# Hybrid attention and recurrence layer on eight cores: token tiles summed before they are turned, and turned between the key blocks

## The edit

The two parts of each token tile are added on VectorE into `hsum`, half a tile (four channel blocks) at a time, and the sum is turned once (48 transposes). ScalarE copies the turned sum as the high part, and VectorE subtracts for the low part. Tiles 2, 3, 0 and 1 stand behind key blocks 7, 8, 9 and 10; tiles 4 and 5 behind block 11, with the last `key_norm` between them. `ATh` is copied in key steps 9 to 11 and lies over other buffers, `ATl` is subtracted on VectorE in place of GpSimd, `hk` has another order of its dimensions, and the loads of `gH`, `gv` and `i` go to other buffers with other waits.

```diff
+HK_AFTER = {7: 2, 8: 3, 9: 0, 10: 1}
+HK_HALVES = [(t, half) for t in (*HK_AFTER.values(), 4, 5) for half in range(2)]
...
-        if i % 2 == 1 and i > 1:
+        if i % 2 == 1 and 1 < i < KBLOCKS - 1:
             products(1)
         if 2 <= i < 2 + LEVELS + 1:
             steps.append(("intra", i - 2))
+        if i in HK_AFTER:
+            steps += [("hk", HK_AFTER[i], 0), ("hk", HK_AFTER[i], 1)]
+    steps += [("own", "gH", 3), ("hk", 4, 0), ("hk", 4, 1), ("kT", KBLOCKS - 2), ("hk", 5, 0), ("hk", 5, 1),
+              ("kT", KBLOCKS - 1)]
...
-             ("k", 2): 1, ("gA", 3): 2, ("k", 3): 1}
-LATE = {("i", 3): MORE, ("v", 0): SCANS, ("wbh", 0): KEYS, ("wbh", 1): TOPS}
+             ("k", 2): 1, ("gA", 3): 2, ("k", 3): 1, ("gH", 0): 0, ("gH", 1): 1, ("gH", 2): 0, ("gH", 3): 0,
+             ("gv", 0): SCANS, ("gv", 1): KEYS, ("gv", 2): 0, ("gv", 3): SCANS, ("i", 0): KEYS, ("i", 1): 0,
+             ("i", 2): SCANS}
+LATE = {("i", 3): MORE, ("v", 0): 1, ("wbh", 0): 2, ("wbh", 1): TOPS}
...
+        hsum = [place("hsum0", [P, KB // 2, P], offset=PROD), place("hsum1", [P, KB // 2, P], offset=YAT)]
...
-        hk = place("hk", [P, KB, 2, TILES, P], F32R, offset=X)
+        hk = place("hk", [P, TILES, 2, KB, P], F32R, offset=X)
...
-        ATh = place("ATh", [P, TILES, HO], F32R, offset=scans)
+        ATh = place("ATh", [P, TILES, HO], F32R, offset=WRAW + 8192)
...
+                if UNITS[n] == ("gv", 0):
+                    sp.wait_ge(kn_ready, KBLOCKS)
+                elif UNITS[n] == ("gv", 1):
+                    sp.wait_ge(kT_ready, KBLOCKS)
...
+            def turn_tokens(t, half):
+
+                n = hk_number(t, half)
+                pe.wait_ge(hsum_ready, n + 1)
+                if n >= 2:
+                    pe.wait_ge(hkl_copied, n - 1)
+                elif n == 1:
+                    pe.wait_ge(gates_taken, 1)
+                for k in range(KB // 2):
+                    last = nc.tensor.transpose(ps[hk_bank(n)][:, k * P:(k + 1) * P], hsum[n % 2][:, k, :], ident)
+                last.then_inc(hk_ready, 1)
...
-            for i in range(2 * TILES):
-                t, part = divmod(i, 2)
-                b = hk_bank(i)
-                if i >= 3:
-
-                    pe.wait_ge(hkl_copied if (i - 3) % 2 else hkh_copied, (i - 3) // 2 + 1)
-                for k in range(KB):
-                    src = hT[:, k, part, t * P:(t + 1) * P].bitcast(F32)
-                    last = nc.tensor.transpose(two(b)[:, k * P:(k + 1) * P], src, ident)
-                last.then_inc(hk_ready, 1)
-                if i in (5, 9):
-                    key_transposes(10 + (i == 9))
...
             pe.wait_ge(kT_copied, KBLOCKS)
-            pe.wait_ge(hkh_copied, TILES)
-            pe.wait_ge(hkl_copied, TILES - 1)
+            pe.wait_ge(hkl_copied, 2 * TILES)
             scores(0)
-            pe.wait_ge(hkl_copied, TILES)
             pe.wait_ge(ATl_ready, TILES // 2)
...
+            def hkh_copy(t, half):
+                n = hk_number(t, half)
+                act.wait_ge(hk_ready, n + 1)
+                f(hk_half(t, half, 0), ps[hk_bank(n)].rearrange("p (k t) -> p k t", t=P), ACT.Copy
+                  ).then_inc(hkh_copied, 1)
...
+                    if at[0] >= KBLOCKS - 3:
+                        ATh_copy(at[0] - KBLOCKS + 3)
...
+            def ATl_part(i):
+                dve.wait_ge(ATh_ready, i + 1)
+                at = slice(2 * i, 2 * i + 2)
+                v.tensor_tensor(ATl[:, at, :], AT[:, at, :], ATh[:, at, :].bitcast(F32),
+                                ALU.subtract).then_inc(ATl_ready, 1)
+
+            def token_sum(n):
+
+                t, half = HK_HALVES[n]
+                if n >= 2:
+                    dve.wait_ge(hk_ready, n - 1)
+                v.tensor_tensor(hsum[n % 2][:], h_half(t, half, 0).bitcast(F32), h_half(t, half, 1).bitcast(F32),
+                                ALU.add).then_inc(hsum_ready, 1)
+
+            def hkl_copy(t, half):
+                n = hk_number(t, half)
+                dve.wait_ge(hkh_copied, n + 1)
+                v.tensor_tensor(hk_half(t, half, 1), ps[hk_bank(n)].rearrange("p (k t) -> p k t", t=P),
+                                hk_half(t, half, 0).bitcast(F32), ALU.subtract).then_inc(hkl_copied, 1)
...
                     next_lo("k", *at)
+                    if at[0] >= KBLOCKS - 3:
+                        ATl_part(at[0] - KBLOCKS + 3)
                 elif what == "intra":
                     intra_pick(*at)
+                    if at[0] == 4:
+                        token_sum(0)
+                        token_sum(1)
+                elif what == "hk":
+                    if at == [5, 0]:
+                        key_norm(KBLOCKS - 1)
+                    hkl_copy(*at)
+                    n = hk_number(*at)
+                    if at[1] == 1 and n + 2 < len(HK_HALVES):
+                        token_sum(n + 1)
+                        token_sum(n + 2)
...
-            for i in range(TILES // 2):
-                pool.wait_ge(ATh_ready, i + 1)
-                at = slice(2 * i, 2 * i + 2)
-                g.tensor_tensor(ATl[:, at, :], AT[:, at, :], ATh[:, at, :].bitcast(F32),
-                                ALU.subtract).then_inc(ATl_ready, 1)
```

More of the change, by code:

```diff
@@ L215, in hybrid_layer @@
         masks = place("masks", [P, LEVELS + 1, TOK], I32)
+        WRAW = top[0]
         wraw = [place(f"wraw{i}", [P, KB, UC]) for i in range(RING)]
@@ L223, in hybrid_layer @@
         yHT = place("yHT", [P, HO], offset=QBD)
+        YAT = top[0]
         yAT = place("yAT", [P, HO])
+        hsum = [place("hsum0", [P, KB // 2, P], offset=PROD), place("hsum1", [P, KB // 2, P], offset=YAT)]
         hq = place("hq", [P, HO])
@@ L366, in hybrid_layer @@
         ATh_ready, ATl_ready = sem("ATh_ready"), sem("ATl_ready")
-        hk_ready, hkh_copied, hkl_copied = sem("hk_ready"), sem("hkh_copied"), sem("hkl_copied")
+        hsum_ready, hk_ready, hkh_copied, hkl_copied = (sem("hsum_ready"), sem("hk_ready"), sem("hkh_copied"),
+                                                        sem("hkl_copied"))
         sum_ready, sum_copied = sem("sum_ready"), sem("sum_copied")
@@ L442, in half_columns, with hk_bank, hk_number, hk_half @@
             return slice(i * HO // 2, (i + 1) * HO // 2)
-        def hk_bank(i):
-            return 2 * ((i + 1) % 3)
+        def hk_bank(n):
+            return (7, 3)[n % 2]
+        def hk_number(t, half):
+            return HK_HALVES.index((t, half))
+        def hk_half(t, half, part):
+            return hk[:, t, part, half * KB // 2:(half + 1) * KB // 2, :]
+        def h_half(t, half, part):
+            return hT[:, half * KB // 2:(half + 1) * KB // 2, part, t * P:(t + 1) * P]
         def tile_rows(a):
@@ L788, in _ @@
                     intra(*at)
+                elif what == "hk":
+                    turn_tokens(*at)
                 elif what == "qss":
@@ L820, in token_sums @@
                         between()
-                    last = mm3(ps[n % 2], hk[:, d, 0, t, :], hk[:, d, 1, t, :], wt_h[:, t, :], wt_l[:, t, :],
+                    last = mm3(ps[n % 2], hk[:, t, 0, d, :], hk[:, t, 1, d, :], wt_h[:, t, :], wt_l[:, t, :],
                                t == 0, t == TILES - 1)
@@ L1169, in kT_copy, with ATh_copy @@
                   ps[6].rearrange("p (h t) -> p h t", h=2), ACT.Copy).then_inc(kT_copied, 1)
+            def ATh_copy(i):
+                if i == 0:
+                    act.wait_ge(intra_used, LEVELS + 1)
+                    released(act, index("gH", 1))
+                at = slice(2 * i, 2 * i + 2)
+                f(ATh[:, at, :], AT[:, at, :], ACT.Copy).then_inc(ATh_ready, 1)
+            def hkh_copy(t, half):
[3 more added lines that the diff above has]
+                  ).then_inc(hkh_copied, 1)
             for what, *at in STEPS:
@@ L1181, in _ @@
                 elif what == "own":
-                    if at[1] == 3:
+                    if at[1] == 3 and at[0] != "gH":
                         finish(at[0])
@@ L1198, in _ @@
                     kT_copy(*at)
+                    if at[0] == KBLOCKS - 2:
+                        finish("gH")
                 elif what == "intra" and at[0] < LEVELS:
                     mix(at[0] + 1)
+                elif what == "hk":
+                    hkh_copy(*at)
                 elif what == "qss":
@@ L1203, in _ @@
                     f(qroot[:], ps[5], ACT.Sqrt, scale=1.0 / DH, bias=epsv[:, 0:1]).then_inc(qroot_ready, 1)
[L1205 to L1220, removed]
             def softmax_exp(h):
@@ L1571, in _ @@
                     v.tensor_tensor(qrope[:], by_head(qsin[:]), by_head(qcos[:]), ALU.add).then_inc(qrope_ready, 1)
[L1572 to L1577, removed]
             def softmax_max(h):
```

## The program it belongs to

```python
h  = _rms(x, norm_gain) * (1 + scale) + shift        # latent tokens; hc for the context in the same way
k  = rope(_qk_heads(h @ W_k, k_norm_gain))           # keys of all tokens; v, i likewise linear in h
o_a = (softmax(q1 k1^T) - lam * softmax(q2 k2^T)) @ v
o_h = hgrn2_bidir(q, f, b, i)                        # recurrence, in scores AT times i
y  = (g_a * (ya @ w_ba) + g_h * (yh @ w_bh)) @ w_o   # ya, yh: normed o_a, o_h times SiLU paths
out = x + gate * y
```

## The kernel as it stood

| | us |
|---|---|
| median of 3 runs (lowest to highest) | 436.48 (435.63 to 437.91) |
| profiled execution | 438.12 |
| its span on the slowest core, the one shown | 436.5 |
| PE busy | 416.2 (95%) |
| DVE busy | 218.9 (50%) |
| ACT busy | 150.7 (35%) |
| POOL busy | 70.9 (16%) |

### One profiled run, no edit

One profiled execution on the slowest core, in us unless ns is written; L12 is line 12 of the kernel. 1 busy time (PEld: TensorE's weight loads), 2 busy tenths in 40 slices (PEclk: granted clock), 3 DMA queues, 4 the chain that ended last, 5 costly groups with the idle time before them and its releaser, 6 DMA issues.

```text
span 436.5 us, 7679 instructions; the slowest of 8 cores (430.2 to 436.5 us)
## 1 busy us (share of the span) xinstructions
PE 416.2 (95%) x2808; PEld 319.9 (73%) x2808; DVE 218.9 (50%) x443; ACT 150.7 (35%) x278; POOL 70.9 (16%) x89
## 2 busy tenths in 40 slices
PE   6897999999997999999999999999999999999997
PEld 6764777458854885787888988897777787886644
DVE  1456368816724696667277555437578842100022
ACT  2754353313212430242155342215745562210110
POOL 0111110000000110010158856242600000100010
PEclk9998999999998999999999999999999999999999
DMA  7999982998057305800705522023022339945493
GB/s 193 323 334 345 321 290 98 292 327 296 0 194 242 145 0 193 288 2 11 280 1 195 194 98 98 0 98 98 0 98 98 104 122 312 374 176 188 130 359 120
DMA packets 12804, 76.75 MB, mean 176 GB/s; under 512 B 1376, under 2 KB 2016, under 8 KB 5088
## 3 DMA queue, kind: packets, MB, share of 16 engines
q1 hardware_dynamic: 12768, 76.27, 50.8%
HBM read 76.00 MB, written 0.26 MB: 175 GB/s over the span
## 4 chain that ended last, share of the span: by engine, by line
PE 72%; DVE 10%; DMA 9%; issue 5%; ACT 2%; SPq 1%; DVEq 0%; POOL 0%; ACTq 0%; POOLq 0%
PE PS L499 17%; PE PS L500 16%; PE PS L501 16%; PE PS L506 10%; DMA wraw_side<-w_units 5%; PE PS L863 3%; DMA wraw<-w_units 2%; DVE gacc L1347 2%; DMA wraw_side<-w_f 1%; PE PS L558 1%; DVE cum L1448 1%; PE PS L833 1%; PE PS L750 1%; PE PS L764 1%; PE PS L843 1%
## 5 line engine op out<-in xcount | busy, mean ns | idle before, releaser
L499 PE MATMUL PS<-hT,wgate 128*128 128x512 f32 (+1 forms) x192 | 71.1, 370 | 3.3 <-DVE wgate L1322 1.6
L500 PE MATMUL PS<-hT,wgate 128*128 128x512 f32 (+1 forms) x192 | 68.5, 357 | 0.0
L501 PE MATMUL PS<-hT,wgate 128*128 128x512 f32 (+1 forms) x192 | 68.4, 356 | 0.0
L499 PE MATMUL PS<-wkey,hT 128*128 128x256 f32 x192 | 55.5, 289 | 0.0
L501 PE MATMUL PS<-wkey,hT 128*128 128x256 f32 x192 | 54.4, 283 | 0.0
L500 PE MATMUL PS<-wkey,hT 128*128 128x256 f32 x192 | 54.3, 283 | 0.0
L499 PEld LDWEIGHTS PS<-hT,wgate 128*128 128x128 f32 x192 | 36.6, 191 | 13.9 <-issue 8.8
L500 PEld LDWEIGHTS PS<-hT,wgate 128*128 128x128 f32 x192 | 36.6, 191 | 5.3 <-issue 0.5
L501 PEld LDWEIGHTS PS<-hT,wgate 128*128 128x128 f32 x192 | 36.5, 190 | 5.3
L499 PEld LDWEIGHTS PS<-wkey,hT 128*128 128x128 f32 x192 | 36.8, 191 | 3.3 <-issue 2.8
L500 PEld LDWEIGHTS PS<-wkey,hT 128*128 128x128 f32 x192 | 36.8, 192 | 0.0
(11 more groups left out here) (242 smaller groups left out, 772.9 us busy)
## 6 DMA issues: line engine op xcount, KB each, us to landing
wraw<-w_units SPq DMA_DIRECT2D x34, 1024.0 KB, 6.8
wraw_side<-w_units SPq DMA_DIRECT2D x12, 1024.0 KB, 12.0
wraw_summed<-w_units SPq DMA_DIRECT2D x4, 1024.0 KB, 12.5
wraw<-w_f SPq DMA_DIRECT2D x7, 512.0 KB, 12.2
xt<-tokens SPq DMA_DIRECT2D x3, 1024.0 KB, 10.5
wraw_more<-w_units SPq DMA_DIRECT2D x3, 1024.0 KB, 13.7
wraw_top<-w_units SPq DMA_DIRECT2D x3, 1024.0 KB, 14.3
wraw_side<-w_b SPq DMA_DIRECT2D x6, 512.0 KB, 7.8
```

Of the source, the lines that this page charges most:

```text
L499: mm(dst, xh, yh, start=first, stop=False)
L500: mm(dst, xh, yl, start=False, stop=False)
L501: return mm(dst, xl, yh, start=False, stop=last)
```

## Expected

TensorE bounded the stretch before, VectorE the closing stage after: 294.0 + 7.6 + 7.6 + 2.8 = 312.0 us to the first scores, against 312.16 before. With nothing shorter behind up to the softmax, 436.8 us, range 433.6 to 439.8.

## Timing with the edit

The edit cost 0.6% of the run time.

The changed kernel is slower, by 0.6%: its ratio to the kernel before is 1.006, with a 95% interval of 1.0038 to 1.0082 over 20 runs of each; disturbed runs are left out of ratios but not of the medians (440.62 and 436.49 us), so the ratio is the number to go by. The ratio puts the changed kernel at 436.49 x 1.006 = 439.1 us. The profiled execution took 436.97 us, its span 435.3 us.

The account below looks back on a forecast made before the run.

Parts of the forecast that it names:

- TensorE saves 48 of 96 transposes: Behind the last key block: halving TensorE's transposes gains 6 us on TensorE alone, some 7 us with the waits between.
- Thirty-two transposes behind key blocks 7 to 10: In the key stage: these transposes, part of the 48 that remain, push every later block back, 0.95 us a tile.
- VectorE becomes the limit: Closing stage: VectorE's sums, differences and ATl parts set the pace, 7.6 us for step 10 and another 7.6 for step 11.
- The last term: Behind step 11, ahead of the first scores: last norm 1.5 us and two differences 1.3 on VectorE, 2.8 us.
- the first scores start when they did before: End of the closing stage: scores may start at 312.0 us against 312.16 before; TensorE's gain becomes waiting for VectorE.
- The clock holds in the likeliest case: Closing stage: no fall of TensorE's granted clock counted in the 436.8 us; chance of within 0.5% is 0.48.
- the strongest way to the slower side: Closing stage: TensorE's idle pieces lower the granted clock, costing about 2 us, 439 us; slower by over 0.5% has chance 0.26.
- The later gate-vector load: Behind the first scores: the load lands about when its first sum wants it; nothing ahead of the softmax gets shorter.

## Looking back

### Why the prediction held for the stage, in part by luck, and gave the clock too little weight

**The main cause.** The forecast was 436.8 us, in a range of 433.6 to 439.8, and the kernel took 439.1, near the upper end. The change leaves TensorE idle for most of 5 us in the closing stage, the stretch from the last key matmul to the first scores (busy 1.09 of 5 us, against 4.92 before), and the granted clock falls to 0.50, 1.2 GHz. With sixteen unused matmuls put into those gaps and nothing else altered, the clock stayed at 1.00 and the kernel took 1.0003 and 1.0004 of the time before, where the changed kernel took 1.0060 and 1.0052. These ratios put the clock at about 0.5%, 2.1 to 2.5 us. The interval of the filled kernel (0.9974 to 1.0032) lies just clear of that of the changed one over 20 runs (1.0038 to 1.0082), though it overlaps the wider one measured beside it (1.0022 to 1.0082), and the second filled interval (0.9970 to 1.0039) touches both. The traces are clearer: with the gaps filled, first scores to end took 124.7 to 125.5 us on all eight cores, twice; unfilled, 126.4 to 127.9 on fourteen of sixteen cores, and 124.8 on the two where the clock came back before the scores.

**TensorE saves 48 of 96 transposes, some 7 us with the waits.** Right in kind. Of this, 3.5 us showed between the last key matmul and the first scores, 16.8 down to 13.3 us.

**Thirty-two transposes behind key blocks 7 to 10 push the later blocks back, 0.95 us a tile, 3.8 in all.** Nearly right; the key stage grew from 90.7 to 94.0 us on every core, 0.8 us a tile.

**In the closing stage VectorE becomes the limit, with 7.6 us for each of steps 10 and 11 and 2.8 behind.** Right in its mechanism. The trace shows 7.29 us for step 10 (290.37 to 297.66) and 7.28 for step 11 (to 304.94). It was shown by taking the subtractions of ATl, the low part of the scan weights, off VectorE, with the gaps filled: 12.8 us from the last key matmul to the scores became 11.4, and the kernel went from 1.0004 to 0.9964. The last term had the path wrong. It let the scores start behind VectorE's last two differences, which ended 3.2 us behind 304.94; they started 3.8 us behind it, at 308.77, because the last normed keys still had to be turned on TensorE and copied by ScalarE. With the gaps filled and the clock at 1.00 these 3.8 us were 3.4.

**So the first scores start when they did before, 312.0 against 312.16 us.** Right: 3.3 us more ahead and 3.5 less behind is -0.2 us, against -0.16 forecast. That it fits to 0.1 us is partly luck. Counted from the first key matmul, step 10 began 2.5 us later than before and not 2.9 (-0.4), the two steps took 14.6 us and not 15.2 (-0.6), and what followed took 3.8 and not 2.8 (+1.0), so the errors cancelled. The equality also holds only with a clock that had already fallen; with the gaps filled the stage took 12.8 us, another 0.5 us less.

**The clock holds in the likeliest case; its fall, 2 us and 439 us, is the strongest way to the slower side.** This is the step that failed, in its weight and not in its mechanism. The prediction saw that TensorE would be idle in pieces for half of ten microseconds, and had a row of the kernel before where 3.33 busy of 5 us was followed by a clock of 0.66. It set that case beside the main one, with a chance of 0.26. It happened on all eight cores, in each of two traces, with 439.1 us. The row should have weighed more: before, no 5 us window from 295 us on, where the closing stage starts, was under 4.15 us busy, while the prediction's own "idle for half" means about 2.5 of 5, less than the 3.33 of that row. The row was not a certainty: in the same early stretch the seven other cores had 3.17 to 3.76 of 5 us busy and kept 1.00. In the closing stage after the change, with 1.07 to 2.57 of 5 us in the emptiest window, no core kept it. The cost is in two places: 0.5 us in the closing stage (13.3 against 12.8) and 2.3 us behind the first scores (127.1 against 124.8, the middles of the cores; 1.8 us by the second trace of the changed kernel, 126.6). On the page's core the first scores took 2.84 us and not 1.52.

The Trainium skill (TensorE: Matmul & The Clock Gate, Part 1) says that TensorE's clock is gated to 1.2 GHz after idleness and that activity releases it; the windows of the page's core, with 1.00, 0.71, 0.50, 0.77 and 1.00 in a row, agree. The same part puts the penalty of warming up, for modeling, under 1% of a typical kernel span; this fall in the middle of a kernel cost 0.5% of it, and was nearly the whole result.

**The later gate-vector load lands about when its first sum wants it.** Nearly: VectorE waited 1.27 us for it. With the gaps filled and these loads unchanged, the time from the first scores to the end was 124.8 us, 0.4 to 0.5 over the 124.3 of before. Less than 0.1 us of that lies between the first scores and the first turn of the softmax weights (9.94 to 9.96 us, against 9.87 to 9.95 before). With the gaps filled and ATl subtracted on GpSimd, the loads still the same, the time to the end was 124.4 or 124.5 on six of eight cores, so the loads, the new order of `hk` and the places of the buffers together cost at most 0.1 or 0.2 us there. What the rest is stays open.

The whole, by the middle of the cores: +3.3 - 3.5 + 2.8 = +2.6 us, and the ratio gives 436.49 x 0.006 = 2.6 us.

### What to carry to other kernels

When work leaves the busy engine and its neighbour's chain takes over the stage, count two prices: the new chain, and what TensorE's clock does in the gaps. Work out how long TensorE will be idle in the new stage, and look in the old trace, on all cores, for what the clock did behind stretches as empty as that. Interleaving work behind earlier blocks is not free where TensorE is full: 3.3 of the 3.5 us won behind were paid ahead. And before you move a load from one engine to another, look at what the first will do meanwhile: three subtractions moved from VectorE to GpSimd slowed VectorE's sums with two SBUF inputs, and of the 1.22 us that the last one freed, 0.95 was lost again.

### What the runs showed of the hardware

- The granted clock of 0.50 lasted beyond the idle time: on the page's core TensorE started the scores at 308.77 us and was at work from there on, and the window 310 to 315 us still had 0.77. The moment of its return differed between executions of one kernel: on two of sixteen cores it was back before the scores. Sixteen matmuls of no use, 0.36 us each, kept it at 1.00 in the closing stage on all eight cores, twice, and twelve were enough in two kernels with ATl off VectorE.
- GpSimd's 128x1024 subtraction took 2.83 us beside VectorE and 2.37 us in the kernel before, while VectorE's 128x512 sums with two SBUF inputs grew from 0.68 us to as much as 2.89; those with one input in PSUM stayed at 1.28 for two, and the casts from PSUM of the kernel before at 1.22. The Trainium skill (SBUF — State Buffer, SBUF: two separate sides) describes one pair of ports shared by the two engines, held for a whole instruction, which a VectorE operation with two SBUF inputs needs against a GpSimd operation that reads SBUF, and which the one that comes second waits for; these numbers agree with it.
